# First input projection on two row tiles, with the transposes of the other three between its blocks

## The chip, the cores and the metric

The kernel runs on one core of a Trainium2 chip. The metric is device time in microseconds of one launch, here the median of three runs.

## The reference

One layer of a hybrid recurrent decoder, for a prompt of 512 tokens and 8 sample tokens that share the weights: 520 rows of 1024 numbers in float32.

```python
xn = _rmsnorm(x, ln1_g)                       # x * rsqrt(mean(x*x) + EPS) * g, row by row
q, fx, v, g, xr, gr = split(xn @ w_in)        # w_in: 1024 x 3072, six parts of 512 columns
xc, buf_new = _causal_conv(xr, buf0, conv_w, conv_b)      # width 4, along the tokens
h, h_last = _rglru(xc, h0, fresh, wx, bx, wa, ba, lam)    # gated linear recurrence
o, S_new = _hgrn2(q, k, v, logf, S0)                      # four heads of 128, with k = 1 - f
out = concat([ya, yb]) @ w_out
x = x + out
x = x + _hier_moe(_rmsnorm(x, ln2_g), ...)    # top group of 4, top 2 of its 8 gated experts
y = _rmsnorm(x, final_g)
```

The new recurrent states and the last convolution inputs are outputs as well.

## The kernel before, in words

The 520 rows lie in five row tiles `X[:, i, :]`: four of 128 rows and one of the 8 sample rows (`ROWS`). Products contract over the 1024 features, so each tile is normed, transposed into `XNT` (feature partitions, 8 groups `k`, tokens along the free axis) and multiplied there by the gain `G1`. For this, in the head of the kernel: ScalarE squares a tile with a running sum (L623), takes the root (L625), VectorE inverts it (L840), ScalarE scales the rows into one of two buffers `XS` (L631), TensorE transposes eight blocks of 128 columns into two PSUM banks (`transpose_rows`, L1313), and VectorE copies each bank to `XNT`, times the gain (`evac_xt`, L830). All five tiles pass through this before TensorE starts a projection (loop at L1323, and the wait at L1329 for the last copy).

Then the six parts of the input projection follow in the order `ORDER`: xr, fx, q, v, gr, g. Each has a weight chunk of 2 MB in one of two buffers `WC`. For a part, `project` (L1331) goes over four blocks `m` of 128 output columns and, in each, over two halves of 260 tokens (`HALF`); a half is eight matmuls that add up in one bank, and the chip runs each float32 matmul as two instructions. ScalarE copies xr halves to `XRt` (L639), VectorE runs the convolution on them once a block is complete (L899). After block 0 of xr TensorE also transposes the parameter rows (L1362 to L1366), from which VectorE works out small vectors (L848 to L888).

Three PSUM banks go round for all of this. The order of their uses is written out by hand in `rotation` (L62); `claim` waits until the bank's last use has been read, `written` and `read` count. An engine's own instructions run in the order in which they are written, and so do the DMAs that SyncE issues on its queue: X tiles 0 to 4 (L402 to L404), the gain `G1` (L407), chunk 0 (L415), nine small parameter loads (L418, L419), chunk 1, router weights, and each later chunk once a buffer is free. GpSimd loads the gate weights at the start (L499) and two sample states into `XS` when the last tile is transposed (L527 to L529, by the count `s_xst`).

Later stages: the recurrences of the heads beside the last projections, the output product (L1497) with the second norm and the router, and a loop over pairs of experts whose weights SyncE loads (L430, L434) into six slots that the first stages used for other things.

Of the kernel before, what the change touches and what calls it, by code (L numbers as in the profile page):

```python
# [28 lines left out]
TOK = SEQ + NS  # L29
HALF = TOK // 2  # L30
KD = D // P
# [30 lines left out]
def rotation():  # L62

    r = []
    for i in range(NT):
        r += [("xt", i, 0), ("xt", i, 1)]
    for name in ("xr", "fx"):
        for m in range(NH):
            r += [(name, m, 0), (name, m, 1)]
            if (name, m) == ("xr", 0):  # L70
                r += [("par", 0), ("par", 1)]
# [24 lines left out]
def build(nc, x_prompt, x_sample, state_hgrn, state_rglru, state_conv, lower_bounds, ln1_g, w_in,  # L96
# [14 lines left out]
    with ExitStack() as ctx:  # L111
# [289 lines left out]
        def _(sp):  # L401
            sp.dma_start(X[:, 0, :], x_rows(0)).then_inc(s_x[0], 16)  # L402
            for i in range(1, NT):
                sp.dma_start(X[0:ROWS[i], i, :], x_rows(i)).then_inc(s_x[i], 16)  # L404
            w_in_v = w_in[0].rearrange("(p k) n -> p k n", k=KD)
            w_out_v = w_out[0].rearrange("(m p) n -> p m n", p=P)
# [4 lines left out]
            for j in range(8):  # L411
# [71 lines left out]
        def _(pool):  # L483
# [42 lines left out]

            pool.wait_ge(s_xst, NT)  # L527
            load_state(0)
# [83 lines left out]
        def _(act):  # L612
# [3 lines left out]
            act.activation(UNUSED[:], EPSC[:], ACT.Sqrt).then_inc(s_unused, 1)  # L616
            for i in range(NT + 1):
                if i < NT:
                    n = ROWS[i]
                    act.wait_ge(s_x[i], 16)  # L620
                    if i >= 2:
                        act.wait_ge(s_ssq, i - 1)
                    act.activation(SQUARES[i % 2][0:n, :], X[0:n, i, :], ACT.Square, accum_out=SSQ[0:n, i:i + 1]).then_inc(s_ssq, 1)  # L623
                    act.wait_ge(s_ssq, i + 1)
                    act.activation(RSTD[0:n, i:i + 1], SSQ[0:n, i:i + 1], ACT.Sqrt, scale=1.0 / D, bias=EPSC[0:n, :]).then_inc(s_root, 1)  # L625
                if i >= 1:
                    n = ROWS[i - 1]
                    act.wait_ge(s_rstd, i)
                    if i >= 3:
                        act.wait_ge(s_xst, i - 2)  # L630
                    act.activation(XS[0:n, (i - 1) % 2, :], X[0:n, i - 1, :], ACT.Copy, scale=RSTD[0:n, i - 1:i]).then_inc(s_xs, 1)  # L631

            def halves(name, m, dst, off, func, **kw):
                for h in range(2):
                    ps = await_ps(act, (name, m, h))
                    read(act.activation(dst[:, m, off + h * HALF:off + (h + 1) * HALF], ps[:, 0:HALF], func, **kw),
                         (name, m, h))

            for m in range(NH):  # L639
                halves("xr", m, XRt, 3, ACT.Copy)  # L640
                if m == 0:

# [103 lines left out]
            for i, c in enumerate(TILE_ORDER):  # L746
# [5 lines left out]
                if i >= 2:  # L752
                    act.wait_ge(s_xst, NT + i - 1)
                    act.wait_ge(s_xn[i % 2], 16 * (i // 2))
# [61 lines left out]
        def _(dve):  # L816
# [24 lines left out]

            invert_root(0, 0)
# [86 lines left out]
            for m in range(NH):  # L929
                for hf in range(2):  # L930
                    ps = await_ps(dve, ("q", m, hf))
                    read(dve.tensor_copy(Qt[:, m, hf * HALF:(hf + 1) * HALF], ps[:, 0:HALF]), ("q", m, hf))
                if m >= 1:
# [376 lines left out]
        def _(pe):  # L1310
# [11 lines left out]

            for i in range(NT):  # L1323
                pe.wait_ge(s_xs, i + 1)
                transpose_rows("xt", i, i)
                bank, use = ROT[("xt", i, 1)]
                pe.wait_ge(s_written[bank], use + 1)
                pe.sem_inc(s_xst, 1)
            await_read(pe, ("xt", NT - 1, 1))  # L1329

            def project(name, j, m):  # L1331

                for hf in range(2):
                    ps = claim(pe, (name, m, hf))
                    for k in range(KD):
                        ins = pe.matmul(ps[:, 0:HALF], WC[:, j % 2, k, m * P:(m + 1) * P],  # L1336
                                        XNT[:, k, hf * HALF:(hf + 1) * HALF], start=(k == 0), stop=(k == KD - 1))
                    written(ins, (name, m, hf))

# [16 lines left out]

            for j, name in ((0, "xr"), (1, "fx")):
                chunk(j)
                for m in range(NH):
                    project(name, j, m)  # L1360
                    if (name, m) == ("xr", 0):
                        pe.wait_ge(s_par, 16 * 9)  # L1362
                        ps = claim(pe, ("par", 0))
                        written(pe.transpose(ps[:, 0:NPAR], PROW[:], IDENT[0:NPAR, 0:NPAR]), ("par", 0))
                        ps = claim(pe, ("par", 1))
                        written(pe.transpose(ps[:, 0:NS * 3 * NH], CROW[:], IDENT[0:NS * 3 * NH, 0:NS * 3 * NH]), ("par", 1))  # L1366
                chunk_done((name, NH - 1, 1))
            chunk(2)
            pe.wait_ge(s_bd, 16 * 4)
            for m in range(NH):  # L1370
# [3 lines left out]
                for name, w in (("gx", BDX), ("ga", BDA)):  # L1374
                    for hf in range(2):
                        ps = claim(pe, (name, m, hf))
                        written(pe.matmul(ps[:, 0:HALF], w[:, m, :], XCt[:, m, hf * HALF:(hf + 1) * HALF],
                                          start=True, stop=True), (name, m, hf))
            chunk_done(("q", NH - 1, 1))
# [280 lines left out]
```

## Time and profile before

| | us |
|---|---|
| median of the three runs | 613.34 |
| the runs | 612.79, 613.34, 618.93 |
| the profiled execution (its span; no other time is given for it) | 613.8 |
| TensorE busy in it | 510.0 (83%) |
| VectorE busy | 229.9 (37%) |
| ScalarE busy | 142.6 (23%) |
| DMA: moved, mean rate | 144.72 MB, 236 GB/s |

The span goes from the first to the last instruction of the core. PE is TensorE's matrix unit and PEld its weight load, DVE is VectorE, ACT ScalarE, POOL GpSimd, SP SyncE. A name with q (SPq) is an engine's queue, where DMAs are issued. "ps" stands for a PSUM bank.

### The profile page before, as it was taken

Reading aid. Unit: us, or ns where it says so; the run is one execution under the profiler, and the core shown is the slowest. Engines: PE = TensorE matmul, PEld = TensorE weight load, DVE = VectorE, ACT = ScalarE, POOL = GpSimd, SP = SyncE. Lnnn points to the kernel's source line nnn. Section 1 sums busy time; section 2 is a strip of 40 time slices with the busy share of each in tenths; the row PEclk is TensorE's granted clock in tenths of the full one; section 3 lists DMA queues with packets and bytes.
Section 4 is the critical chain, followed back from the end, with each engine's and each line's share of the span. In section 5 each row is a group of like instructions: output and inputs, shape, how many; then the busy total and the mean of one; then the engine's idle time right before and its main releaser. Section 6 shows DMA issues by size and latency. Waiting matters only on the chain.

```text
span 613.8 us, 6206 instructions
## 1 busy us (share of the span) xinstructions
PE 510.0 (83%) x2320; PEld 299.7 (49%) x2320; DVE 229.9 (37%) x519; ACT 142.6 (23%) x267; POOL 70.6 (11%) x95
## 2 busy tenths in 40 slices
PE   3999999999999997899953898999688877777600
PEld 3788888646888873354543333333333323332200
DVE  2274112296679766533382211122111001110158
ACT  7211124640435627121120000110000000000233
POOL 4100000010032021000001111112110011100114
PEclk9999999999999999999975799999998888887955
DMA  8503030313035144893084299999999999997173
GB/s 295 186 2 138 0 138 0 137 38 139 0 108 186 59 115 169 334 418 143 34 325 154 71 396 422 420 419 421 417 422 419 421 419 422 420 420 309 77 282 139
DMA packets 33158, 144.72 MB, mean 236 GB/s; under 512 B 6489, under 2 KB 6661, under 8 KB 20320
## 3 DMA queue, kind: packets, MB, share of 16 engines
q1 hardware_dynamic: 25560, 126.75, 51.6%
q0 software_dynamic: 6976, 15.44, 7.7%
q10 hardware_dynamic: 592, 2.13, 0.9%
q8 instruction: 19, 0.31, 0.2%
q14 instruction: 11, 0.09, 0.0%
HBM read 137.49 MB, written 15.10 MB: 249 GB/s over the span
## 4 chain that ended last, share of the span: by engine, by line
PE 21%; SPq 19%; DMA 12%; DVE 5%; issue 2%; ACT 1%; POOL 0%; DVEq 0%; POOLq 0%; ACTq 0%
SPq L430 13%; PE ps L1497 8%; PE ps L1574 6%; SPq L434 6%; DMA SLOT<-in_exp_w 5%; DMA XS<-xn_rows,SRCI 4%; PE ps L1598 2%; DMA WC<-expert_rows 2%; DVE X L1295 2%; PE ps L1536 1%; PE ps L1563 1%; DMA expert_rows<-VR,DSTI 1%; PE ps L1320 0%; PE ps L1616 0%; DVE SLOT L1305 0%
## 5 line engine op out<-in xcount | busy, mean ns | idle before, releaser
L1336 PE MATMUL ps<-XNT,WC 128*128 128x260 f32 x640 | 145.3, 387 | 1.2 <-PE ps L1336 0.6
L1336 PEld LDWEIGHTS ps<-XNT,WC 128*128 128x128 f32 x640 | 122.1, 192 | 23.6 <-issue 4.0
L1243 DVE TENSOR_TENSOR BDX<-ps,BDX 128x256 f32<-128x256 f32 x16 | 6.8, 425 | 143.5 <-ACT BDX L774 143.5
L1497 PE MATMUL ps<-WC,GY 128*128 128x512 f32 x128 | 57.1, 597 | 2.6 <-DVE GY L1132 2.1
L1574 PE MATMUL ps<-SLOT,XNT 128*64 128x512 f32 x192 | 50.2, 683 | 10.2 <-DMA SLOT<-in_exp_w 10.2
L1574 PE MATMUL ps<-WC,XNT 128*64 128x512 f32 x80 | 40.1, 660 | 10.6 <-DMA GY<-in_exp_w 10.6
L774 ACT ACTIVATE BDX<-ps 128x256 f32<-128x256 f32 x16 | 6.1, 383 | 179.5 <-PE ps L1574 179.5
L1574 PE MATMUL ps<-T,XNT 128*64 128x512 f32 x80 | 38.7, 641 | 6.7 <-DMA XRC<-in_exp_w 6.6
L1574 PE MATMUL ps<-GY,XNT 128*64 128x512 f32 x80 | 40.2, 661 | 0.0
L584 POOL DMA_INDIRECT expert_rows<-VR,DSTI x16 | 16.0, 1003 | 207.2 <-PE ps L1563 106.5
L1574 PE MATMUL ps<-XRC,XNT 128*64 128x512 f32 x80 | 38.8, 642 | 0.0
L1497 PEld LDWEIGHTS ps<-WC,GY 128*128 128x128 f32 x128 | 23.7, 190 | 30.1 <-issue 27.3
L1574 PEld LDWEIGHTS ps<-SLOT,XNT 128*64 128x64 f32 x192 | 16.2, 157 | 40.0 <-issue 39.8
L1238 DVE TENSOR_TENSOR XNT<-ps,G 128x512 f32<-128x512 f32 x32 | 20.6, 686 | 23.1 <-PE ps L1563 23.1
L1563 PE MATMUL ps<-IDENT,XS 128*128 128x128 f32 x128 | 19.3, 298 | 11.0 <-DMA XS<-xn_rows,SRCI 9.7
L1385 PE MATMUL ps<-WC,XNT 128*128 128x512 f32 x64 | 28.2, 596 | 0.3 <-DVE Vt L970 0.3
L1574 PEld LDWEIGHTS ps<-WC,XNT 128*64 128x64 f32 x80 | 11.7, 151 | 33.7 <-issue 33.4
L1251 DVE COPY VR<-ps 128x512 f32<-128x512 f32 x16 | 11.1, 692 | 44.3 <-PE ps L1598 44.3
L576 POOL DMA_INDIRECT XS<-xn_rows,SRCI x16 | 16.3, 1016 | 93.5 <-DVE SRCI L1267 82.7
L1574 PEld LDWEIGHTS ps<-T,XNT 128*64 128x64 f32 x80 | 11.3, 146 | 28.5 <-issue 28.3
L1320 PE MATMUL ps<-IDENT,XS 128*128 128x128 f32 (+1 forms) x80 | 14.3, 333 | 10.7 <-ACT XS L631 10.3
L1563 PEld LDWEIGHTS ps<-IDENT,XS 128*128 128x128 f32 x128 | 16.8, 197 | 12.5 <-issue 10.7
(271 smaller groups left out, 661.5 us busy)
## 6 DMA issues: line engine op xcount, KB each, us to landing
SLOT<-in_exp_w SPq DMA_DIRECT2D x36, 1024.0 KB, 25.7
WC<-in_exp_w SPq DMA_DIRECT2D x20, 1024.0 KB, 26.9
T<-in_exp_w SPq DMA_DIRECT2D x15, 1024.0 KB, 23.9
WC<-in_w_in SPq DMA_DIRECT2D x6, 2048.0 KB, 9.1
XRC<-in_exp_w SPq DMA_DIRECT2D x10, 1024.0 KB, 25.2
GY<-in_exp_w SPq DMA_DIRECT2D x10, 1024.0 KB, 25.9
XNT<-in_exp_w SPq DMA_DIRECT2D x5, 1024.0 KB, 30.0
WC<-in_w_out SPq DMA_DIRECT2D x2, 2048.0 KB, 7.8
```

What stands on the lines that cost most here:

```text
L430: sp.dma_start(W13[slot][:, half, :, :], w[0, e].rearrange("(p k) f -> p k f", k=KD)).then_inc(s_w13[slot], 16)
L434: sp.dma_start(W2[slot], exp_w2[0, e].rearrange("(p j) d -> p j d", j=2)).then_inc(s_w2[slot], 16)
L576: pool.indirect_dma_start(out=XG[q % 2], out_offset=None, in_=xn_dram, in_offset=bass.IndirectOffsetOnAxis(ap=SRCI[:, q:q + 1].bitcast(U32 ...
L584: pool.indirect_dma_start(out=ye_dram, out_offset=bass.IndirectOffsetOnAxis(ap=DSTI[:, q:q + 1].bitcast(U32), axis=0), in_=YO[:], in_offse ...
L1238: dve.tensor_tensor(XGT[q % 2][:, 4 * j:4 * j + 4, :], PS[j][:, :].rearrange("p (k t) -> p k t", k=4), bc(G2[:, 4 * j:4 * j + 4], 2, P), A ...
L1295: dve.scalar_tensor_tensor(out=X[0:n, c, :], in0=YE[c][0:n, k, :], scalar=WK[0:n, k, at:at + 1], in1=X[0:n, c, :], op0=ALU.mult, op1=ALU.a ...
L1320: ins = pe.transpose(ps[:, k * P:k * P + n], xv[:, 4 * j + k, :], IDENT[0:n, 0:n])
L1336: ins = pe.matmul(ps[:, 0:HALF], WC[:, j % 2, k, m * P:(m + 1) * P], XNT[:, k, hf * HALF:(hf + 1) * HALF], start=(k == 0), stop=(k == KD - 1))
L1385: ins = pe.matmul(ps[:, :], XNT[:, k, c * P:(c + 1) * P], WC[:, 1, k, :], start=(k == 0), stop=(k == KD - 1))
L1497: ins = pe.matmul(ps[:, :], rows, weights, start=(j == 0), stop=(j == 2 * NH - 1), skip_group_check=True)
L1563: ins = pe.transpose(PS[k // 4][:, (k % 4) * P:(k % 4 + 1) * P], xv[:, k, :], IDENT[:])
L1574: ins = pe.matmul(PS[2 + q % 2][at:at + CAP, :], XGT[q % 2][:, k, at:at + CAP], W13[(2 * q + two) % NSLOT][:, :, k, :], start=(k == 0), st ...
```

## The change

Five things change together. The token halves become 256 and 264 (`PART`), so that the first half is exactly row tiles 0 and 1. TensorE transposes tiles 0 and 1, runs the first half of all four xr blocks, with the transposes of tiles 2, 3 and 4 behind blocks 1, 2 and 3, then the parameter transposes, then the second half of all four blocks; `rotation` follows that order. SyncE loads X0, X1, the gain and chunk 0, and X2 to X4 behind chunk 0. The scaling of rows goes from ScalarE to VectorE (`scale_rows`). GpSimd's wait for the last transposes takes the bank's own count, and the count `s_xst` is left to the second norm. The q, gx and ga stages take the new halves, with no other edit.

```diff
-HALF = TOK // 2
+PART = (0, 2 * P, TOK)
...
 def rotation():
-    for i in range(NT):
+    for i in range(2):
         r += [("xt", i, 0), ("xt", i, 1)]
...
+    for m in range(NH):
+        r += [("xr", m, 0)]
+        if m >= 1:
+            r += [("xt", m + 1, 0), ("xt", m + 1, 1)]
+    r += [("par", 0), ("par", 1)]
+    for m in range(NH):
+        r += [("xr", m, 1)]
+    for m in range(NH):
+        r += [("fx", m, 0), ("fx", m, 1)]
...
         def _(sp):
+            load_x(0)
+            load_x(1)
...
                 sp.dma_start(WC[:, j % 2, :, :], src).then_inc(s_wc[j % 2], 16)
                 if j == 0:
+                    for i in range(2, NT):
+                        load_x(i)
...
-            pool.wait_ge(s_xst, NT)
+            await_ps(pool, ("xt", NT - 1, 1))
...
         def _(act):
-                if i >= 1:
-                    n = ROWS[i - 1]
-                    act.wait_ge(s_rstd, i)
-                    if i >= 3:
-                        act.wait_ge(s_xst, i - 2)
-                    act.activation(XS[0:n, (i - 1) % 2, :], X[0:n, i - 1, :], ACT.Copy, scale=RSTD[0:n, i - 1:i]).then_inc(s_xs, 1)
...
-            for m in range(NH):
-                halves("xr", m, XRt, 3, ACT.Copy)
-                if m == 0:
+            for h in range(2):
+                for m in range(NH):
+                    evacuate("xr", m, h, XRt, 3, ACT.Copy)
+                if h == 0:
                     act.wait_ge(s_vec, 2)
                     act.activation(VEC[:, V_T0:V_T0 + 8], VEC[:, V_T0:V_T0 + 8], ACT.Exp).then_inc(s_vexp, 1)
...
         def _(dve):
+            def scale_rows(i):
+                n = ROWS[i]
+                invert_root(i, i)
+                dve.wait_ge(s_rstd, i + 1)
+                if i >= 2:
+                    await_ps(dve, ("xt", i - 2, 1))
+                dve.tensor_scalar(XS[0:n, i % 2, :], X[0:n, i, :], RSTD[0:n, i:i + 1], None, ALU.mult).then_inc(s_xs, 1)
+
+            scale_rows(0)
+            scale_rows(1)
             dve.wait_ge(s_gain[0], 16)
-            for i in range(NT):
-                if i + 1 < NT:
-                    invert_root(i + 1, i + 1)
-                evac_xt("xt", i, G1, XNT[:, :, i * P:i * P + ROWS[i]], ROWS[i])
+            evac_x(0)
+            evac_x(1)
+            scale_rows(2)
+            scale_rows(3)
+            evac_x(2)
+            scale_rows(4)
+            evac_x(3)
+            evac_x(4)
...
-            for i in range(NT):
-                pe.wait_ge(s_xs, i + 1)
-                transpose_rows("xt", i, i)
-                bank, use = ROT[("xt", i, 1)]
-                pe.wait_ge(s_written[bank], use + 1)
-                pe.sem_inc(s_xst, 1)
-            await_read(pe, ("xt", NT - 1, 1))
+            def project_part(name, j, m, hf):
+                lo, hi = PART[hf], PART[hf + 1]
+                ps = claim(pe, (name, m, hf))
+                for k in range(KD):
+                    ins = pe.matmul(ps[:, 0:hi - lo], WC[:, j % 2, k, m * P:(m + 1) * P], XNT[:, k, lo:hi],
+                                    start=(k == 0), stop=(k == KD - 1))
+                written(ins, (name, m, hf))
...
+            transpose_x(0)
+            transpose_x(1)
+            chunk(0)
+            await_read(pe, ("xt", 1, 1))
+            for m in range(NH):
+                project_part("xr", 0, m, 0)
+                if m >= 1:
+                    transpose_x(m + 1)
+            pe.wait_ge(s_par, 16 * 9)
...
+            await_read(pe, ("xt", NT - 1, 1))
+            for m in range(NH):
+                project_part("xr", 0, m, 1)
+            chunk_done(("xr", NH - 1, 1))
+            chunk(1)
+            for m in range(NH):
+                project("fx", 1, m)
+            chunk_done(("fx", NH - 1, 1))
```

`transpose_x(i)` waits for the scaled rows of tile i and calls `transpose_rows`; `evac_x(i)` is `evac_xt` of that tile; `load_x(i)` is the old DMA of a tile; `evacuate` is the old copy of one half, with the bounds of `PART`.

## Rows read from the trace of the kernel before

**Rows 1.** The page: two rows of the busy tenths in 40 slices.
```profile
PE 3999999999999997899953898999688877777600
DMA  8503030313035144893084299999999999997173
```
**Rows 2.** Chain of waits in order of time, two pieces (start us, us, what).
```profile
240.00 0.15 DVE OS L1068 x2
...
409.21 0.33 SPq L430
```
**Rows 3.** Waits of PE, 30 to 330 us, the longest (waited for: total us, times, longest).
```profile
PE ps L1552 <- DVEq L1221: 4.0, 1, 4.0
```
**Rows 4.** Timeline, 0 to 20 us (start us, us, engine line op xcount [idle before]).
```profile
6.68 0.29 ACT L625 ACTIVATE RSTD<-SSQ,EPSC 128x1 f32<-128x1 f32 x1
...
8.16 1.94 PE L1320 MATMUL ps<-IDENT,XS 128*128 128x128 f32 x8 [8.16 <-ACT XS L631]
...
12.53 0.69 DVE L835 TENSOR_TENSOR XNT<-ps,G 128x512 f32<-128x512 f32 x1 [1.14 <-PE ps L1320]
...
13.78 1.97 PE L1320 MATMUL ps<-IDENT,XS 128*128 128x128 f32 x8 [0.43 <-ACT XS L631]
...
19.77 9.27 PE L1336 MATMUL ps<-XNT,WC 128*128 128x260 f32 x32 [0.30 <-DVE XNT L835]
```
**Rows 5.** DMA issues at 1.26, 2.2, 3.5 us: KB each, us to landing.
```profile
X<-in_x_prompt SPq DMA_DIRECT2D x1, 512.0 KB, 4.1
...
X<-in_x_prompt SPq DMA_DIRECT2D x1, 512.0 KB, 7.2
...
WC<-in_w_in SPq DMA_DIRECT2D x1, 2048.0 KB, 12.9
```
**Rows 6.** Timeline, VectorE's first convolution instruction.
```profile
36.13 0.55 DVE L901 TENSOR_SCALAR XRC<-XRC,PARAM 128x512 f32<-128x512 f32 x1
```
**Rows 7.** Stretches of 1 us: busy of each engine, PEclk, DMA share, GB/s.
```profile
13.00:14.00 1.00, 0.57 (x3) 0.23 (x2) 0.84 (x3) 1.00 (x2) 0.00 (x0) 1.00 1.06 389
14.00:15.00 1.00, 1.00 (x6) 1.00 (x6) 0.21 (x3) 0.97 (x4) 0.00 (x0) 1.00 1.05 384
15.00:16.00 1.00, 0.75 (x4) 0.35 (x2) 0.84 (x2) 1.00 (x2) 0.00 (x0) 1.00 1.11 354
16.00:17.00 1.00, 0.82 (x4) 0.82 (x5) 0.54 (x2) 0.56 (x2) 0.00 (x0) 1.00 1.10 358
```
**Rows 8.** Line 1336, 19.9 to 23.3 us, then 24.2 to 50.8: ns min/median/max.
```profile
L1336 PE MATMUL ps<-XNT,WC x8: 641/641/783, 19.8 to 22.9; 128*128 128x260 f32 x8
...
L1336 PE MATMUL ps<-XNT,WC x119: 382/382/487, 23.8 to 50.4; 128*128 128x260 f32 x119
```
**Rows 9.** Timeline, ScalarE's copies of xr halves 1, 2, 3 and 8.
```profile
25.57 0.39 ACT L636 ACTIVATE XRC<-ps 128x260 f32<-128x260 f32 x1 [7.85 <-PE ps L1336]
...
29.07 0.39 ACT L636 ACTIVATE XRC<-ps 128x260 f32<-128x260 f32 x1 [3.12 <-PE ps L1336]
...
33.32 0.39 ACT L636 ACTIVATE XRC<-ps 128x260 f32<-128x260 f32 x1 [2.35 <-PE ps L1336]
...
50.86 0.39 ACT L636 ACTIVATE XRC<-ps 128x260 f32<-128x260 f32 x1 [3.12 <-PE ps L1336]
```
**Rows 10.** Chain of waits: transposes of the second norm, an 8-row tile and a full one.
```profile
274.90 0.99 PE ps L1320 x8
...
290.81 0.90 PE ps L1320 x8
```
**Rows 11.** Stretches around a transpose, before a clock drop, and in it.
```profile
289.80:292.80 3.00, 2.85 (x14) 1.73 (x13) 1.89 (x3) 1.19 (x3) 0.00 (x0) 1.00 0.00 0
...
440.00:443.50 3.50, 0.44 (x4) 0.25 (x3) 1.29 (x2) 0.00 (x0) 1.70 (x2) 1.00 1.01 421
443.80:447.00 3.20, 2.73 (x8) 1.00 (x10) 0.00 (x0) 0.00 (x0) 0.00 (x0) 0.50 1.01 415
```

More of the change, by code:

```diff
@@ L401, in _, with load_x @@
         def _(sp):
-            sp.dma_start(X[:, 0, :], x_rows(0)).then_inc(s_x[0], 16)
-            for i in range(1, NT):
+            def load_x(i):
                 sp.dma_start(X[0:ROWS[i], i, :], x_rows(i)).then_inc(s_x[i], 16)
+            load_x(0)
+            load_x(1)
             w_in_v = w_in[0].rearrange("(p k) n -> p k n", k=KD)
@@ L616, in _, with evacuate @@
             act.activation(UNUSED[:], EPSC[:], ACT.Sqrt).then_inc(s_unused, 1)
[L617 to L625, printed above, removed]
-                if i >= 1:
-                    n = ROWS[i - 1]
-                    act.wait_ge(s_rstd, i)
-                    if i >= 3:
-                        act.wait_ge(s_xst, i - 2)
-                    act.activation(XS[0:n, (i - 1) % 2, :], X[0:n, i - 1, :], ACT.Copy, scale=RSTD[0:n, i - 1:i]).then_inc(s_xs, 1)
+            for i in range(NT):
+                n = ROWS[i]
+                act.wait_ge(s_x[i], 16)
+                if i >= 2:
+                    act.wait_ge(s_ssq, i - 1)
+                act.activation(SQUARES[i % 2][0:n, :], X[0:n, i, :], ACT.Square, accum_out=SSQ[0:n, i:i + 1]).then_inc(s_ssq, 1)
+                act.wait_ge(s_ssq, i + 1)
+                act.activation(RSTD[0:n, i:i + 1], SSQ[0:n, i:i + 1], ACT.Sqrt, scale=1.0 / D, bias=EPSC[0:n, :]).then_inc(s_root, 1)
+            def evacuate(name, m, h, dst, off, func, **kw):
+                lo, hi = PART[h], PART[h + 1]
+                ps = await_ps(act, (name, m, h))
+                read(act.activation(dst[:, m, off + lo:off + hi], ps[:, 0:hi - lo], func, **kw), (name, m, h))
             def halves(name, m, dst, off, func, **kw):
                 for h in range(2):
[L635 to L639, printed above, removed]
-                halves("xr", m, XRt, 3, ACT.Copy)
-                if m == 0:
+                    evacuate(name, m, h, dst, off, func, **kw)
+            for h in range(2):
+                for m in range(NH):
+                    evacuate("xr", m, h, XRt, 3, ACT.Copy)
+                if h == 0:
                     act.wait_ge(s_vec, 2)
@@ L752, in _ @@
                 if i >= 2:
-                    act.wait_ge(s_xst, NT + i - 1)
+                    act.wait_ge(s_xst, i - 1)
                     act.wait_ge(s_xn[i % 2], 16 * (i // 2))
@@ L931, in _ @@
                     ps = await_ps(dve, ("q", m, hf))
-                    read(dve.tensor_copy(Qt[:, m, hf * HALF:(hf + 1) * HALF], ps[:, 0:HALF]), ("q", m, hf))
+                    read(dve.tensor_copy(Qt[:, m, PART[hf]:PART[hf + 1]], ps[:, 0:PART[hf + 1] - PART[hf]]), ("q", m, hf))
                 if m >= 1:
@@ L1321, in transpose_rows @@
                     written(ins, (name, i, j))
-            for i in range(NT):
-                pe.wait_ge(s_xs, i + 1)
-                transpose_rows("xt", i, i)
-                bank, use = ROT[("xt", i, 1)]
-                pe.wait_ge(s_written[bank], use + 1)
-                pe.sem_inc(s_xst, 1)
-            await_read(pe, ("xt", NT - 1, 1))
+            def project_part(name, j, m, hf):
[5 more added lines that the diff above has]
+                written(ins, (name, m, hf))
             def project(name, j, m):
                 for hf in range(2):
[L1334 to L1338, printed above, removed]
+                    project_part(name, j, m, hf)
             def short_tile(ps, products):
@@ L1355, in chunk_done, with transpose_x @@
                 pe.sem_inc(s_wc_free, 1)
[L1357 to L1367, printed above, removed]
+            def transpose_x(i):
+                pe.wait_ge(s_xs, i + 1)
+                transpose_rows("xt", i, i)
+            transpose_x(0)
[7 more added lines that the diff above has]
+            pe.wait_ge(s_par, 16 * 9)
+            ps = claim(pe, ("par", 0))
+            written(pe.transpose(ps[:, 0:NPAR], PROW[:], IDENT[0:NPAR, 0:NPAR]), ("par", 0))
+            ps = claim(pe, ("par", 1))
+            written(pe.transpose(ps[:, 0:NS * 3 * NH], CROW[:], IDENT[0:NS * 3 * NH, 0:NS * 3 * NH]), ("par", 1))
+            await_read(pe, ("xt", NT - 1, 1))
[6 more added lines that the diff above has]
+            chunk_done(("fx", NH - 1, 1))
             chunk(2)
@@ L1376, in _ @@
                         ps = claim(pe, (name, m, hf))
-                        written(pe.matmul(ps[:, 0:HALF], w[:, m, :], XCt[:, m, hf * HALF:(hf + 1) * HALF],
-                                          start=True, stop=True), (name, m, hf))
+                        lo, hi = PART[hf], PART[hf + 1]
+                        written(pe.matmul(ps[:, 0:hi - lo], w[:, m, :], XCt[:, m, lo:hi], start=True, stop=True), (name, m, hf))
             chunk_done(("q", NH - 1, 1))
```

9 lines of the change are left out of this document (4 added, 5 removed).

## The prediction

> **What bounds the kernel now.** I read the page first: over a span of 613.8 us TensorE is busy in nine tenths or more of 17 of the 19 slices from the second to the twentieth, and from the twenty-fourth to the thirty-sixth the DMA engines are [rows 1]. The chain of waits in order of time comes next. It can be followed back to 240 us only: from there it runs through the output stage and the first expert blocks, and from 409 us through SyncE's issue of expert weights, that is, through full DMA queues [rows 2]. Those loads wait for expert buffers, which free when the first experts are computed, so a chain that starts earlier starts the loads earlier. Before 240 us the waits of TensorE stand in for the chain: between 30 and 330 us its longest single wait is 4.0 us, for VectorE's routing, and that one is local work too [rows 3]. So the kernel is a rigid train from the first projection to the end, and what the head of the kernel saves should be saved at the end. The head is the only stretch that the change reorders, and there I read the timeline.
>
> In it the first transposes start at 8.16 us, each full tile takes 1.94 to 1.97 us, four tiles of 128 rows and one of 8 are through by 19.5 us, and the projection starts at 19.77 us [rows 4]. The first weights had landed at 3.5 + 12.9 = 16.4 us [rows 5], so they were not what it waited for: it was the chain square, root, scale, transpose, evacuate over five tiles.
>
> **The new start of the projection.** It needs three things. First, the work on tiles 0 and 1: ScalarE has the root of tile 1 at 6.68 + 0.29 = 7.0 us as before [rows 4], and VectorE inverts it and scales. A tensor_scalar of 512 columns took 0.55 us [rows 6], so 1.1 us for 1024. XS of tile 0 is ready near 6.9 us, of tile 1 near 8.3; transposes of both run back to back from 7.0 to 11.0 us; their four evacuations at 0.69 us each [rows 4], which VectorE starts after its second scaling at 8.3, end at 11.8. The gain vector, now behind one MB less, is there before them. Second, the weights. The queue carries X0, X1, the gain, then 2 MB of weights; X2, X3 and X4 (1082 KB) move behind them. X1 lands at 1.26 + 4.1 = 5.4 as before. The byte curve around the old landing reads 389, 384, 354 and 358 GB/s for 13 to 17 us [rows 7]; with 1082 KB less to carry the weights are through when the old curve was that much short of its end: 147 KB after 16.0, 354 and 384 KB in the two slices before, and 197 KB at 389 GB/s, which is 13.5 us. The other bound: X3 landed at 2.2 + 7.2 = 9.4 [rows 5], 4.0 us after X1, and if all of that is won the weights land at 12.4. I take 13.5, because the slow stretch of the curve before 12 us is shared with GpSimd's gate loads, which don't move; 12.4 stays as an end. The upper end is 16.4, no gain at all. So the weights are last, TensorE idles some 2.7 us after its transposes, and the first product starts at 13.7: **6.1 us earlier** than 19.8.
>
> **What the projection then costs.** The first products are slow: 641 ns for each until 23.4 us, 382 ns from 24 us on [rows 8], and the rate agrees: the first block of 16 (8 row groups, two passes) took from 19.77 to its evacuation at 25.57, 5.8 us, the next 3.5 us [rows 4, 9]. The page prints a full granted clock there, yet the doubled durations are those of 1.2 GHz against 2.4; it came up 4.0 us after unbroken products began. I let the new first block take 5.8 us again. A block of 256 columns is 3.45 us, one of 264 is 3.56 (3.5 scaled by columns); three and four of them, 24.6 us, against seven at 3.5, 24.5: nothing.
>
> Then the moved transposes. Tiles 2 and 3 left the head and stand between blocks, at the high clock: eight took 0.90 us where products surround them, and eight of the 8-row tile 0.99 [rows 10]. Sum **2.9 us given back**. The pause for the parameter transposes was 33.32 - 29.07 - 3.5 = 0.75 us [rows 9], half of it waiting for a bank; behind tile 4's transposes the bank is long read, and what stays is those two transposes and the wait for tile 4's evacuation, 0.3 us before the old start too [rows 4]. I count 0.5: 0.2 won.
>
> Sum: 6.1 - 2.9 + 0.2 = **3.4 us**, so the last xr block is evacuated at 47.5 instead of 50.86 [rows 9].
>
> **Edits I cost at nothing, and their cover.** X2, X3, X4 land near 14.9, 16.3 and 16.4 by the same rate. From the landing of X1 to the end of its root were 1.6 us, so ScalarE has the root of tile 2 at 16.5 and of tile 4 at 19.7; the first block is ready at 19.5 and its copy waits 0.2 us, which nobody feels, as its bank is wanted at 23.5. VectorE has scaled tile 2 by 17.8 and TensorE wants it at 23: 5 us of cover. A later tile 2 would stop TensorE outright, since it stands in its queue ahead of block 2. The scaling of tile 2 also waits for the transposes of tile 0, done at 9. Tile 4 is scaled behind tile 2's evacuation, 6 us ahead of its use. SyncE's nine parameter loads and chunk 1 stand behind the same issues and the same bytes as before. VectorE's parameter chain, which ended at 36.1 [rows 6], ends 4 us later, at 40; the convolutions behind it want whole rows, which come every 3.56 us from 37 on, and at four instructions of 0.55 us or somewhat more for a block, under 3 us, they are over by 52. The gate products want them after fx, whose eight halves take 28 us from 47.5 on. GpSimd's two state loads go out 13 us later and are first used by the sample states, behind the v product. Chunk 2's weights are asked for 3.4 us earlier.
>
> **Rivals.** *Quicker head*, two forms: weights at 12.4 give 4.5 us in all, 608.8. Or the clock is already up when the projection starts, since the transposes of tiles 0 and 1 now run 4 us unbroken, where before each tile was followed by a gap of 0.4 us or more: the first block then takes 3.5 instead of 5.8, 607.6; both together 606.5. For: the products ran unbroken when it came up. Against: in the head five tiles' transposes with short gaps didn't raise it [rows 4, 8]. The Trainium skill (TensorE: Matmul & The Clock Gate, Part 4: PE-mode transpose) says that the full clock does not engage for transposes; by that this form falls away, and no row here separates the two.
>
> *Weights no earlier*: the engines take the 2 MB and the X loads behind them together, the landing stays at 16.4, the start is 16.6, 2.9 us of the gain go: 612.8. Then the change doesn't do what it says. Against: X1, X3 and chunk 0 landed in their order, at 5.4, 9.4 and 16.4 [rows 5].
>
> *The gain is swallowed later*, by a wait that the trace hides under TensorE's queue: 613.3. Against: [rows 3].
>
> *Slower*: a transpose between two blocks makes the clock fall, and the block behind it runs at 1.2 GHz. Place: blocks 2 and 3 of the first part and block 0 of the second, each behind transposes. Price: 3.45 + 3.45 + 3.5 = 10.4 us lost, 7.0 net, 620.3; it decides from the first such block on, which alone eats the gain. For: in the expert stage the granted clock does drop to 0.50 for whole stretches. Against: there TensorE had been idle before; around the transposes of the output stage it stays at 1.00 [rows 11]. The same rule of the skill speaks for this rival, as blocks would be broken by work that doesn't hold the clock; by it the time would be 620.3, but the row at 289.8 has just such a break of 0.9 us and doesn't show it.
>
> **Numbers.** Forecast 63%, quicker head 14%, no earlier weights 12%, swallowed 7%, slower 4%. The sum stands against the profiled execution: 613.8 - 3.4 = 610.4. The median of the runs shown, 613.34, lies 0.5 us below that execution, so 609.9. Its own range is 608.8 to 611.4 (landing at 12.4 to 14.5, and the clock up to 1 us of cost later). The whole range goes down to 607.5, one form of the quicker head, and up to 613.0, which takes in the unchanged landing. A difference under 1%, 6.1 us, is about what a measurement of this kernel can't tell from none: faster by more needs both forms of the quicker head, 5%; slower by more is the falling clock, 4%; the rest 91%.
>
> **What would show it.** After: weights landing at 13.5 (issue to landing 11 us or so); first transposes at 7; products from 13.7, with a gap of some 2.7 us ahead of them; products of some 640 ns for the first 4 us, 382 after; eight transposes in about 1 us at 23, 27 and 32; the xr blocks over at 47.5; every later mark of the chain 3.4 us earlier. Wrong would be: weights at 16, products of 640 ns behind a transpose, TensorE waiting for XS of tile 2, or marks that stop leading somewhere after 60 us.

## The result, and the profile after

Over 20 runs each the changed kernel took 612.46 us in the median (609.59 to 616.2) and the kernel before 615.53 (612.19 to 618.93): a ratio of 0.9963, with a 95% interval from 0.9945 to 0.998. That is 2.3 us of 615.5, between 1.2 and 3.4. The ratio is not the quotient of the two medians, which lie 3.1 us apart; that too is inside the interval. The gain is small and it is real: the interval leaves out 1. The 615.53 us of 20 runs is 2.2 us above the 613.34 of three runs on which the forecast was built. The profiled execution's span is 610.5 us, against 613.8.

The head after, from the timeline (start us, us, engine line op, idle time before and what ended it). L1343 are the transposes, L1351 the projections, L638 ScalarE's copies of xr blocks out of PSUM, L841 VectorE's copies of transposed tiles, L631 the squares.

```profile
7.00 3.65 PE L1343 MATMUL ps<-IDENT,XS 128*128 128x128 f32 x16 [7.00 <-DVE XS L855]
...
10.69 0.69 DVE L841 TENSOR_TENSOR XNT<-ps,G 128x512 f32<-128x512 f32 x1 [0.16 <-PE ps L1343]
...
14.58 9.73 PE L1351 MATMUL ps<-XNT,WC 128*128 128x256 f32 x32 [3.92 <-DMA WC<-in_w_in]
...
15.95 1.06 ACT L631 ACTIVATE T<-X 128x1024 f32<-128x1024 f32 x1 [8.83 <-DMA X<-in_x_prompt]
...
17.65 0.75 DVE L855 TENSOR_SCALAR XS<-X,RSTD 128x1024 f32<-128x1024 f32 x1
...
20.89 0.38 ACT L638 ACTIVATE XRC<-ps 128x256 f32<-128x256 f32 x1 [0.54 <-PE ps L1351]
...
24.14 1.05 PE L1343 MATMUL ps<-IDENT,XS 128*128 128x128 f32 x8
24.34 0.39 ACT L638 ACTIVATE XRC<-ps 128x256 f32<-128x256 f32 x1 [3.07 <-PE ps L1351]
...
28.69 0.39 ACT L638 ACTIVATE XRC<-ps 128x256 f32<-128x256 f32 x1 [3.95 <-PE ps L1351]
...
33.03 0.38 ACT L638 ACTIVATE XRC<-ps 128x256 f32<-128x256 f32 x1 [3.96 <-PE ps L1351]
...
38.17 0.39 ACT L638 ACTIVATE XRC<-ps 128x264 f32<-128x264 f32 x1 [2.61 <-PE ps L1351]
...
48.85 0.39 ACT L638 ACTIVATE XRC<-ps 128x264 f32<-128x264 f32 x1 [3.17 <-PE ps L1351]
```

These lines show the new order and its price. Transposes of both tiles run from 7.00 to 10.65, the last copy ends at 11.4, and TensorE then stands still for 3.9 us until a DMA, chunk 0. The first product comes at 14.58 instead of 19.77 [rows 4]: 5.2 us earlier. The first block is ready after 6.3 us, where before it was 5.8 [rows 9]. From 24.34 to 28.69 a block and eight transposes take 4.35 us, 0.9 more than the 3.45 of a block alone; across the transposes of tile 4 and of the parameters a block takes 5.14 us. The last xr block is copied at 48.85 against 50.86: **2.0 us**.

The chain of waits shows that this lead runs on unchanged to 245 us and then varies. First the kernel after, then the kernel before (start us, us, what):

```profile
238.00 0.15 DVE OS L1091 x2
...
245.05 8.83 PE ps L1531 x16
...
253.91 0.70 DVE X L1216
...
560.73 7.09 PE ps L1608 x32
567.81 3.45 PE ps L1632 x16
```

```profile
247.03 7.15 PE ps L1497 x16
...
254.20 0.70 DVE X L1193
...
561.29 9.68 PE ps L1574 x32
570.97 3.47 PE ps L1598 x16
```

At 238 us the lead is 2.00 (240.00 in [rows 2]), at 245 it is 1.98, and over the next sixteen products, the same work in both, it shrinks to 0.29. At 561 us it is 0.56, and one expert block later 3.16. The work there is the same in both kernels, and the second traces below put the low stretches elsewhere, so neither step comes from the change. The stretches say why (us, busy us of PE, PEld, DVE, ACT, POOL with counts, granted clock, DMA share, GB/s), after and before:

```profile
245.10:248.40 3.30, 3.30 (x4) 1.46 (x5) 1.40 (x10) 0.00 (x0) 1.04 (x2) 0.50 0.73 199
```

```profile
559.80:566.40 6.60, 5.11 (x12) 1.64 (x14) 0.00 (x0) 0.00 (x0) 0.32 (x1) 0.50 0.63 260
```

Each execution has stretches at 1.2 GHz behind idle time of TensorE, and not the same ones. The changed kernel drew one at 245 us, worth 1.7 us (TensorE was busy for 1.9 of the 4 us ahead of it), and the kernel before one at 560 us, worth 2.6 us (busy for 2.9 of the 4.8 us ahead). So of the 3.3 us between the two spans 2.0 come from the head and 0.9 from these two stretches; the other 0.4 was not followed. One pair of traces can't be read for a change of this size at its end; the marks of the head can, with the spread that the second traces show.

### The profile page after: what moved, and what is told of

Its sections match the earlier page's. It is cut to its first block, busy times and chain, and to the rows that moved or that the text cites. A ratio compares the mean times of both kernels' runs of the same rounds, so it can differ in the third digit from the quotient of the medians.

```text
span 610.5 us, 6202 instructions
## 1 busy us (share of the span) xinstructions
PE 507.3 (83%) x2320; PEld 299.1 (49%) x2320; DVE 234.5 (38%) x524; ACT 137.4 (23%) x262; POOL 71.5 (12%) x95
## 4 chain that ended last, share of the span: by engine, by line
PE 22%; SPq 19%; DMA 9%; DVE 6%; issue 2%; ACT 2%; DVEq 0%; POOL 0%; POOLq 0%; ACTq 0%
SPq L439 13%; PE ps L1531 8%; PE ps L1608 7%; SPq L443 6%; DMA SLOT<-in_exp_w 5%; PE ps L1632 3%; DVE X L1318 3%; DMA XS<-xn_rows,SRCI 2%; PE ps L1597 1%; PE ps L1570 1%; DMA SLOT<-expert_rows 1%; DMA expert_rows<-VR,DSTI 1%; PE ps L1343 1%; PE ps L1650 0%; DVE SLOT L1328 0%
## 5 line engine op out<-in xcount | busy, mean ns | idle before, releaser
L1351 PE MATMUL ps<-XNT,WC 128*128 128x264 f32 (+1 forms) x640 | 146.2, 389 | 4.6 <-DMA WC<-in_w_in 3.9
L1351 PEld LDWEIGHTS ps<-XNT,WC 128*128 128x128 f32 x640 | 122.5, 193 | 27.0 <-DMA WC<-in_w_in 4.3
L1531 PE MATMUL ps<-WC,GY 128*128 128x512 f32 x128 | 58.8, 612 | 2.6 <-DVE GY L1155 2.1
L1608 PE MATMUL ps<-SLOT,XNT 128*64 128x512 f32 x192 | 47.5, 652 | 10.2 <-DMA SLOT<-in_exp_w 10.2
L1608 PE MATMUL ps<-WC,XNT 128*64 128x512 f32 x80 | 40.1, 660 | 10.4 <-DMA GY<-in_exp_w 10.4
L1597 PE MATMUL ps<-IDENT,XS 128*128 128x128 f32 x128 | 19.3, 299 | 10.9 <-DMA XS<-xn_rows,SRCI 9.4
L1632 PE MATMUL ps<-SLOT,BDA 128*64 128x512 f32 x96 | 21.8, 593 | 0.8 <-ACT BDA L784 0.8
```

What stands on the lines that cost most here:

```text
L1351: ins = pe.matmul(ps[:, 0:hi - lo], WC[:, j % 2, k, m * P:(m + 1) * P], XNT[:, k, lo:hi], start=(k == 0), stop=(k == KD - 1))
L1531: ins = pe.matmul(ps[:, :], rows, weights, start=(j == 0), stop=(j == 2 * NH - 1), skip_group_check=True)
L1597: ins = pe.transpose(PS[k // 4][:, (k % 4) * P:(k % 4 + 1) * P], xv[:, k, :], IDENT[:])
L1608: ins = pe.matmul(PS[2 + q % 2][at:at + CAP, :], XGT[q % 2][:, k, at:at + CAP], W13[(2 * q + two) % NSLOT][:, :, k, :], start=(k == 0), st ...
L1632: ins = pe.matmul(PS[5 + half][at:at + CAP, :], HT[q % 2][:, j, at:at + CAP], W2[(2 * q + two) % NSLOT][:, j, half * 512:(half + 1) * 512] ...
```

## The experiments

### What sets the start: weights, and who slows them

Chunk 0 landed 12.3 us behind its issue at 2.19 us, at 14.5, not at 13.5. The suspicion was GpSimd's four gate-weight loads, which run through the same engines from 7 to 11 us. In the first experiment they wait for chunk 0.

```diff
 # e1_gate_late
-            for bd, w in ((BDX, lru_wx), (BDA, lru_wa)): ...  pool.dma_start(...)
...
+            pool.wait_ge(s_wc[0], 16)           # behind the last iota
+            for bd, w in ((BDX, lru_wx), (BDA, lru_wa)): ...  pool.dma_start(...)   # the same loads
```

> The changed kernel, with GpSimd's four gate-weight loads moved behind its constants and behind the landing of chunk 0. In the changed kernel chunk 0 landed at 14.4 us, not at 13.5, and between 8 and 12 us only about half of the usual number of its 2 KB rows moved per us. Theory (the gate loads share the 16 DMA engines with chunk 0): without them the slow stretch goes, chunk 0 lands at 12.4 to 12.8 us, the first product starts 1.7 us earlier (12.7 to 13.0), the last xr block is evacuated at 47 instead of 48.85, give or take 1.5 for the moment at which the clock comes up; total 1 to 2 us under the changed kernel. Rival (the 2 KB rows of chunk 0 are slow by themselves beside the 4 KB rows of X): landing stays at 14.2 to 14.4 and nothing moves.

Measured: ratio 0.9927 (0.9903 to 0.9951). Chunk 0 landed 10.5 us behind its issue, at 12.7; first product at 12.74, last xr copy at 46.14. The interval overlaps the changed kernel's by a little, so that the gain over it rests on these marks of one trace. The stretch from 8 to 12 us, changed kernel first, then this one:

```profile
8.00:12.00 4.00, 2.65 (x13) 2.25 (x11) 2.87 (x5) 0.00 (x0) 1.76 (x8) 1.00 1.05 247
```

```profile
8.00:12.00 4.00, 2.35 (x12) 1.95 (x10) 2.67 (x4) 0.00 (x0) 0.00 (x0) 1.00 1.02 380
```

The DMA engines are busy all the time in both (share above 1), but they move 247 GB/s with the gate loads among the weights and 380 without. The gate loads are 256 KB; over these four us the engines move 0.53 MB less with them. The rival, slow 2 KB rows, falls. A second trace of the changed kernel (below) has chunk 0 11.5 us behind its issue, so what the gate loads cost its landing is 1.0 to 1.8 us.

```diff
 # e2_old_load_order
-            load_x(0)
-            load_x(1)
+            for i in range(NT):
+                load_x(i)
...
-                    for i in range(2, NT):
-                        load_x(i)
```

> The changed kernel with X0 to X4 loaded ahead of the gain and chunk 0, as before; all else as changed. Theory (the landing of chunk 0 sets the start): chunk 0 lands at 16.4, first product at 16.6 instead of 14.6, last xr evacuation near 50.8, and the whole change is worth nothing: 0 to 0.5 us under the kernel before. Rival (the order of loads does nothing, the gain comes from the reordered transposes alone): start and total as in the changed kernel.

Measured: ratio 1.0021 (0.9992 to 1.005), first product at 16.95, last xr copy at 51.67. Without the order of loads the change is worth nothing. In this run chunk 0 landed 13.4 us behind its issue. The other edits alone start the products 2.8 us earlier than in the first trace of the kernel before; the moved transposes eat 2.6 of that, and the first block took 6.8 us here.

```diff
 # e3_scalar_scales; the calls of scale_on_act between the squares, and behind the second xr copy, are left out
+            def scale_on_act(i):
+                n = ROWS[i]
+                act.wait_ge(s_rstd, i + 1)
+                if i >= 2:
+                    await_ps(act, ("xt", i - 2, 1))
+                act.activation(XS[0:n, i % 2, :], X[0:n, i, :], ACT.Copy, scale=RSTD[0:n, i:i + 1]).then_inc(s_xs, 1)
...
-                dve.tensor_scalar(XS[0:n, i % 2, :], X[0:n, i, :], RSTD[0:n, i:i + 1], None, ALU.mult).then_inc(s_xs, 1)
```

> The changed kernel with the scaling of rows back on ScalarE, 1.15 us a tile in place of 0.75 to 0.88 on VectorE. Theory: the rows of tile 1 are ready 1.3 us later (9.5), the evacuation of tile 1 ends near 13.0 instead of 11.4, still ahead of chunk 0 at 14.4, so the first product stays at 14.6 and the total within 0.5 us of the changed kernel. Rival (VectorE's scaling is part of the gain): the start slips past 15 us, or ScalarE, now with squares, scales and copies, delays the first xr evacuations so that TensorE waits for a bank near 24 us; 0.5 to 1.5 us lost.

Measured: ratio 0.9945 (0.9916 to 0.9973), first product at 14.35, last xr copy at 47.51. Transposes started at 8.30 instead of 7.01 and ended at 11.95, still ahead of the weights. The first xr copy did slip, to 22.15, behind ScalarE's scaling, but the next came at 23.00 and the one after 4.35 us later, so TensorE lost nothing. The edit that moves the scaling to VectorE is worth nothing that these runs can show, as long as weights come last; this run's ratio is lower than the changed kernel's, and the two intervals overlap.

```diff
 # e4_split_weights
+                    sp.dma_start(WC[:, 0, 0:KD // 2, :], src[:, 0:KD // 2, :]).then_inc(s_w0a, 16)
+                    sp.dma_start(WC[:, 0, KD // 2:, :], src[:, KD // 2:, :]).then_inc(s_wc[0], 16)
...
-            chunk(0)
+            pe.wait_ge(s_w0a, 16)
             await_read(pe, ("xt", 1, 1))
+            for part in range(2):
+                if part == 1:
+                    chunk(0)
+                for m in range(2):
+                    ps = claim(pe, ("xr", m, 0))
+                    for k in range(4 * part, 4 * part + 4):
+                        ... # the matmul of project_part; written() behind the second part
```

> The changed kernel with chunk 0 loaded in two DMAs of four feature groups each; TensorE sums groups 0 to 3 of xr blocks 0 and 1 into two banks when the first MB is there, then groups 4 to 7. Theory (only the arrival of weights holds the start; the next thing to wait for is the evacuation of tile 1 at 11.4): the first MB lands near 9.5, products start at 11.6, three us earlier, run slowly (0.43 us each) for 3.5 to 7 us, the second MB is there at 14.4 before they need it, last xr evacuation near 46, total 2.5 to 3.5 us under the changed kernel. Rival (the head is bound by DMA work as a whole, X2 to X4 come later or the clock comes up later): products start early but wait again near 15 to 16 us, or for tile 2, and the last xr evacuation moves by under 1 us.

Measured: ratio 0.9927 (0.99 to 0.9954), last xr copy at 45.25. TensorE and ScalarE in its head:

```profile
7.01 3.65 PE L1348 MATMUL ps<-IDENT,XS 128*128 128x128 f32 x16 [7.01 <-DVE XS L860]
...
11.49 7.15 PE L1396 MATMUL ps<-XNT,WC 128*128 128x256 f32 x32 [0.83 <-issue]
...
20.47 0.62 ACT L643 ACTIVATE XRC<-ps 128x256 f32<-128x256 f32 x2
...
20.88 0.71 PE L1348 MATMUL ps<-IDENT,XS 128*128 128x128 f32 x4 [1.81 <-ACT XRC L643]
```

Products start at 11.49, as expected, 3.1 us earlier than with one DMA. Thirty-two of them take 7.15 us, all at the high rate: the clock had come up at 10.9 us, when TensorE had done nothing but transposes. And a wait takes the place of the old one: ScalarE copies the first xr block only behind the squares of tiles 2 to 4, at 20.47, and TensorE needs that bank for the second half of tile 2's transposes: 1.8 us idle. The prediction had costed this wait at nothing, and it is nothing as long as the first block is late.

### The clock in the head

```diff
 # e5_fill_products
+            def fill(n):
+                for _ in range(n):
+                    pe.matmul(PS[B_O][:, 0:512], IDENT[:], VR[:, 0:512], start=True, stop=True, skip_group_check=True)
+            pe.wait_ge(s_init, 4)
+            fill(6)
             transpose_x(0)
             transpose_x(1)
+            fill(7)
```

> The changed kernel with idle time of TensorE filled by products whose result nobody reads: six of 512 columns on constants before the first transposes (1.7 to 6.9 us) and seven between the transposes of tile 1 and the first product. Theory (the slow first block is a clock that comes up only after TensorE has worked for some time, whatever the work is): the clock is up before the first product, the first xr block takes 3.5 us instead of 6.3, the transposes of tiles 0 and 1 take 1 to 2 us each, first product still at 14.6, last xr evacuation at 46.0 to 46.5 instead of 48.85, total 2 to 2.8 us under the changed kernel. Rival (the clock depends on nothing that TensorE did in the head, it comes up at its own moment): first block still 5 to 6.5 us; and if the clock stays low through the filling, the seven take 6 us in place of 3 and the start slips to 16.6.

Measured: ratio 0.9943 (0.9911 to 0.9975). Its filling was twice too long:

```profile
1.82 7.60 PE L1383 MATMUL ps<-VR,IDENT 128*128 128x512 f32 x12 [1.82 <-DVE VR L834]
9.26 2.17 PE L1343 MATMUL ps<-IDENT,XS 128*128 128x128 f32 x16
11.27 6.17 PE L1383 MATMUL ps<-VR,IDENT 128*128 128x512 f32 x14
17.28 4.91 PE L1351 MATMUL ps<-XNT,WC 128*128 128x256 f32 x22
```

Six matmuls are twelve instructions, and a matmul of 512 columns takes twice what was reckoned, so that the first product slipped to 17.28. The clock was up, from 6.3 us on: sixteen transposes in 2.17 us instead of 3.65, and the first xr block copied at 20.93, 3.65 us after its start. The last xr copy, 48.89, equals the 48.85 of the changed kernel, because what the clock gave (2.7 us) the late start took (2.7 us). So the slow first block depends on what TensorE did before it.

```diff
 # e6_fill_transposes
             transpose_x(1)
+            for _ in range(17):
+                pe.transpose(PS[B_O][:, 0:P], IDENT[:], IDENT[:])
```

> The changed kernel with 17 transposes of a constant behind those of tiles 0 and 1, so that TensorE does nothing but transposes from 7.0 to 14.5 us. In the run with split weights the clock came up at 10.9 us, before any product had run. Theory (transposes raise the clock like products): full clock is recorded before 14.5 us, the first block takes 3.5 us, last xr evacuation near 46. Rival (the skill's page TensorE: Matmul & The Clock Gate, Part 4: the full clock does not engage for transposes): the clock comes up only behind 17 us, the first block takes 5.5 to 6.5 us and the last xr evacuation stays at 48 to 49.

Measured: ratio 0.9881 (0.9834 to 0.9928), from two runs of this kernel only; last xr copy at 46.19. TensorE's timeline, and under it line 1351 from 14 to 18 us (ns min/median/max) in this run and then in the changed kernel:

```profile
7.00 3.65 PE L1343 MATMUL ps<-IDENT,XS 128*128 128x128 f32 x16 [7.00 <-DVE XS L855]
10.45 2.69 PE L1384 MATMUL ps<-IDENT 128*128 128x128 f32 x17
14.47 7.17 PE L1351 MATMUL ps<-XNT,WC 128*128 128x256 f32 x32 [1.34 <-DMA WC<-in_w_in]
...
L1351 PE MATMUL ps<-XNT,WC x16: 379/379/483, 14.5 to 17.8; 128*128 128x256 f32 x16
...
L1351 PE MATMUL ps<-XNT,WC x8: 633/635/796, 14.6 to 17.7; 128*128 128x256 f32 x8
```

TensorE did only transposes until 13.1 us, the last of them twice as fast as the first, and the first products take 379 ns, not 635. Transposes raise the clock. The Trainium skill (TensorE: Matmul & The Clock Gate, Part 4: PE-mode transpose) says that the full clock does not engage for them; for the float32 transposes here this run decides against it. The last xr copy comes 2.7 us earlier than in the changed kernel's first trace (1.0 us earlier than in its second), about what the slow first block had cost there.

### Combinations

`e7_split_gate_late` joins the edits of e4 and e1. `e8_split_late_fill` adds the filling of e5 (six before, three behind), with the same error of size.

> Split chunk 0 and late gate loads together. Theory (both shorten the arrival of weights, and behind that stands the evacuation of tile 1): first MB near 8.8 us, products from 11.5 as with the split alone, second MB at 12.7; X2 to X4 land 1.8 us earlier, so ScalarE is through with its squares by 18.5 and copies the first xr block when it is ready; the stall of 1.8 us for that copy at 19.1 us in the split run goes. Last xr evacuation 43.5 to 45.5 (45.25 with the split alone, whose clock happened to be up at once), total 3.5 to 5 us under the changed kernel's. Rival (the two gains overlap fully): total as with either alone.

> As the previous one, with six filling products before the first transposes and three behind tile 1's. Theory: the clock is up in most executions before 11.2 us, products start at 11.1 to 11.5, both first blocks are over at 18.2, last xr evacuation 42.8 to 43.5 in all of them, total 1 to 1.5 us under the previous run and 6 us or more under the kernel before. Rival (the clock does not stay up over the wait for the rows of tile 0, or VectorE's evacuations are the bound): no difference from the previous run.

Measured: e7 has ratio 0.9876 (0.9845 to 0.9906), 608.81 us against 616.65, first product at 11.12, last xr copy at 44.58, and TensorE's wait for ScalarE's copy is gone. Its trace leads the first one of the kernel before by 6.3 us at 50 us and by 6.3 at 237. At the end the interval speaks: it stands for 5.8 to 9.6 us, so at least most of what the head saves arrives. e8 has 0.9899 (0.9867 to 0.9932), first product at 13.84, last xr copy at 45.45: the filling held up the start by 2.7 us against e7.

```diff
 # e9_all_three, on top of e7
+            fill(20)                            # pe.transpose(PS[B_O][:, 0:P], IDENT[:], IDENT[:])
             transpose_x(0)
             transpose_x(1)
+            fill(3)
...
+                if i == NT - 1:                 # ScalarE, ahead of tile 4's square
+                    evacuate("xr", 0, 0, XRt, 3, ACT.Copy)
```

> Split chunk 0, late gate loads, and the clock raised ahead: 20 transposes of a constant before those of tile 0 (from about 1.7 to 6.3 us) and three behind tile 1's; ScalarE copies the first xr block ahead of tile 4's square. The filling is at most 0.23 us a transpose, so unlike the filling with products of 512 columns (which took twice what had been reckoned and pushed the first product to 17.3) it is over in time. Theory: the clock is up by 7 to 9 us in every execution, the first product starts at 11.1 as in the split run with late gates, both first blocks are over at 18.1, last xr evacuation 43.0 to 43.5 (44.58 there), total 1 us under that run and 7 to 8 us under the kernel before. Rival (what sets the time now is no longer the head): no difference from that run.

Measured: ratio 0.9887 (0.9844 to 0.993), 608.2 us against 614.79, last xr copy at 43.36.

```profile
1.60 4.53 PE L1392 MATMUL ps<-IDENT 128*128 128x128 f32 x20 [1.60 <-POOL IDENT L506]
6.75 1.16 PE L1352 MATMUL ps<-IDENT,XS 128*128 128x128 f32 x8 [0.62 <-DVE XS L864]
8.08 1.31 PE L1352 MATMUL ps<-IDENT,XS 128*128 128x128 f32 x8 [0.17 <-DVE XS L864]
...
10.52 7.14 PE L1406 MATMUL ps<-XNT,WC 128*128 128x256 f32 x32 [0.80 <-DMA WC<-in_w_in]
```

The clock is up at 6.6 us and stays up through the head. TensorE waits once, 0.9 us, for ScalarE's copy of the first block. The profiled lead over e7 is 1.2 us in the head and 1.3 at the end, but the two intervals cover each other, so that the runs don't tell e9 from e7. Both beat the changed kernel: their intervals end at 0.9906 and 0.993, the changed kernel's begins at 0.9945.

### The same two kernels once more

> The kernel before, unchanged, one more execution with a trace. Theory (the moments at which the clock rises and falls differ from execution to execution, and each stretch at the lower clock costs 1 to 2 us): first product at 19.8 again and last xr evacuation at 50.5 to 52, but the recorded clock changes at other moments, with or without a drop near 245 us and near 560 us, and marks behind 250 us off by up to 2 us either way. Rival (the two kernels differ later by themselves): every mark within 0.3 us of the first trace, no drop near 245 us.

> The changed kernel, unchanged, one more execution with a trace. Theory: first product at 14.4 to 14.6 again, first xr block in 3.5 to 6.8 us depending on when the clock comes up (6.3 in the first trace), last xr evacuation 46 to 49.3; the drop of the clock at 245 us may be absent, and then the marks behind it stand 1.7 us earlier. Rival: every mark within 0.3 us of the first trace.

The kernel before: products began at 21.08 us, 1.3 later, because the gain vector came late (VectorE waited for it, and tile 1 was scaled at 11.49), yet the first block was copied at 24.87, earlier than the 25.57 of the first trace: the clock was up at 19.3. The last xr copy came at 50.16. The clock fell at 237.8 and not at 560. The span was 610.3, against 613.8 for the same program. The changed kernel: chunk 0 landed 11.5 us behind its issue, first product 13.77, last xr copy 47.17, no fall at 245 us, span 609.1. Its head, in stretches:

```profile
7.00:10.40 3.40, 3.38 (x16) 3.27 (x16) 2.85 (x5) 0.01 (x1) 2.53 (x10) 1.00 1.07 292
10.40:13.70 3.30, 0.21 (x2) 0.00 (x0) 0.83 (x2) 0.00 (x0) 0.00 (x0) 1.00 1.02 319
13.80:17.20 3.40, 3.40 (x8) 2.75 (x9) 0.62 (x2) 2.09 (x4) 0.00 (x0) 0.51 1.05 345
17.30:20.00 2.70, 2.70 (x14) 2.39 (x13) 1.11 (x3) 2.30 (x7) 0.00 (x0) 1.00 1.04 375
```

Here the record of the clock begins at 10.4 us, behind the transposes, with the full clock; TensorE then idles for weights, and the first products run at a granted 0.51, eight of them in 3.4 us, until it rises again. So the transposes of two tiles do raise the clock in some executions. Here it fell again at 13.85 us, just after a wait of 3.15 us for chunk 0; in e4, e6 and e9, where TensorE waited 0.8 to 1.3 us between transposes and products, it stayed up.

The marks of the two pairs together (us):

| | first product | first block takes | last xr copy | span |
|---|---|---|---|---|
| before, first trace | 19.77 | 5.8 | 50.86 | 613.8 |
| changed, first trace | 14.58 | 6.3 | 48.85 | 610.5 |
| before, second trace | 21.08 | 3.8 | 50.16 | 610.3 |
| changed, second trace | 13.77 | 5.5 | 47.17 | 609.1 |

The head saves 2.0 us in the first pair and 3.0 in the second; the spans differ by 3.3 and by 1.2. The runs' 2.3 us (1.2 to 3.4) agree with the head, and neither pair of spans could have said it.

## Why the prediction was right or wrong

**The verdict was missed.** The prediction gave 91% to no difference, on the ground that under 1% can't be told from none. That step failed: with 20 runs on each side the interval is 0.35% wide, and a gain of 0.37% stands clear of it. The sum spoke of 3.4 us, 0.56%, and that gain should have had the chance of being measured.

**The time was missed, mostly by its base.** Forecast were 609.9 us, with a range of its own from 608.8 to 611.4; measured were 612.46, outside it and inside the whole range (607.5 to 613.0). Of the 2.6 us between, 2.2 are the base: 613.34 was the median of three runs, and 20 runs gave 615.53. The rest is the gain, 3.1 us between the medians where 3.4 were forecast. By the ratio the gain is 2.3 us, and 3.4 lies at the very end of its interval. The mechanism, an earlier start paid for in part by moved transposes, held; what follows are the terms of the sum.

**The arrival of weights was mis-sized.** This term holds 0.9 of the 1.4 us by which the head saved less than 3.4 in the first pair of traces. The forecast put the landing at 13.5 and the start at 13.7, 6.1 us earlier; it was 14.5 and 14.58, 5.2 us. In the second trace the start, 13.77, is the forecast one; e3 and e6, with the same order of loads, started at 14.35 and 14.47, nearer the first. The sum had counted bytes through the old curve: chunk 0 is through when all that moved before, less 1.08 MB, has moved. The rows say how far that goes, from the start to the landing of chunk 0 (last number GB/s), in the kernel before, the changed one and its second trace:

```profile
0.00:16.40 16.40, 6.11 (x25) 4.93 (x26) 5.00 (x15) 12.53 (x21) 7.47 (x26) 1.00 0.90 298
```

```profile
0.00:14.50 14.50, 3.65 (x16) 3.27 (x16) 5.38 (x12) 4.26 (x8) 8.34 (x26) 1.00 0.89 283
```

```profile
0.00:13.70 13.70, 3.60 (x16) 3.28 (x16) 5.51 (x12) 4.26 (x8) 8.24 (x26) 1.00 0.88 277
```

Before, 4.89 MB had moved, so the sum expects 3.81. The second trace has 3.79, as counted. The first has 4.10: 0.3 MB more went through ahead of chunk 0's last rows, and at the 400 GB/s of that stretch they are 0.75 of the missing microsecond. What goes through meanwhile are the X tiles, the next loads in the queue: X2's 4 KB packets start at 12.2 us, and 169 packets of X2 and X3 (0.69 MB) have started by 14.5, against 95 (0.39 MB) by 13.7 in the second trace. The rest, 0.2 us, is the rate from 11 to 12 us, 238 GB/s against 320 before. So the premise that the landing follows from a count of bytes failed: loads behind chunk 0 pass its last rows, and not by the same amount in each execution. Why the amount differs stays open. GpSimd's gate loads hold chunk 0 up (e1), but the old curve held them already, and they explain at most these 0.2 us of the miss.

**The first block** was mis-sized: it took 6.3 us where the sum let it take 5.8 again, so the head lost 0.5 us that stood at nothing. It is no constant: 3.8 and 5.8 us for the kernel before, 5.5 and 6.3 for the changed one. In the second pair it takes 1.7 us of a start that is 7.3 us earlier (1.3 of them because the gain vector was late before). The forecast's range had a margin of 1 us for it. The prediction also calls 641 ns against 382 doubled, which is a factor of 1.7; what doubles is the time from one product to the next, 3.40 us for eight at the low clock (e11) against 3.5 for sixteen.

**The moved transposes** cost what the sum said: 0.9 us each for tiles 2 and 3, and 1.6 us for tile 4 and the parameters together. Less the old pause of 0.75 that is 2.6 us given back, against 2.7 in the sum (whose 2.9 should have read 2.8: 0.90 twice and 0.99).

**The covers held.** Tile 2 was scaled at 18.4 us and wanted at 24.1; VectorE's convolutions, later, held up nobody; the lead of 2.00 us at 49 us was 2.00 at 238. The cover of ScalarE's first copy is gone once the head gets faster (e4).

**The rivals.** No earlier weights: false as a whole, and e2, where the old order of loads made it true, lost the whole gain; a part of its mechanism, X tiles taken together with the end of chunk 0, is most of what made the landing late. Swallowed later: false (e7). A falling clock behind interleaved transposes: false, blocks 2 and 3 ran at 3.45 us. The quicker head with the clock already up: the prediction let the rule of the Trainium skill argue it down; the transposes did bring the clock up in e11, but it fell again as the products began, and where TensorE was kept at work until 13.1 us (e6) it was worth 2.7 us. The prediction named marks that stop leading somewhere after 60 us as a sign of error. From 254 us the lead is down to 0.3 us, and yet this was no error of the forecast: it is the draw of the clock: e11 has no low stretch there.

## What to carry to other kernels

When a start is moved forward, ask which transfer it then waits for and who else is on the engines at that moment: here 256 KB of scattered loads that nobody needed before the third chunk held back the critical 2 MB by 1.0 to 1.8 us, and a load queued behind the critical one passed its last rows. The clock that the first products find depends on what TensorE did just before, so idle time there can be filled with short work, sized from a row of the same data type so that it is over in time (e5 and e8 show what too much of it costs). For a change under 1% read marks in the stretch that it touches, in two traces of each kernel, and let many runs give the verdict.

## What the runs showed that I had not expected

Transposes raise TensorE's clock (e6: sixteen in 3.65 us at first, then seventeen in 2.69 us across the rise; products of 379 ns right after). A clock that was up is down again after TensorE has waited 3.15 us for a DMA (e11, granted 0.51). A load can pass the last rows of the one ahead of it in the same queue: 0.39 to 0.69 MB of the X tiles behind chunk 0 had started before it landed. Ahead of the first recorded change the profile prints a granted clock of 1.00 even where instructions take the durations of 1.2 GHz [rows 8]. And the kernel before has spans of 613.8 and 610.3 us in two traces whose head differs by 0.7 us; 2.6 us of the rest is the stretch at 1.2 GHz at 560 us, which the second trace has not.
